# Modulation rows, first units and weight sums of a macaron layer's first FFN moved to other places in the program

### What does this kernel compute?

```python
c_act = silu(c)                                  # one conditioning vector
mod = c_act @ w_mod + b_mod                      # 9 * 1024 numbers: 72 rows of 128
sh1, sc1, g1, sh2, sc2, g2, sh3, sc3, g3 = split(mod, 9)
h = rms_norm(x, norm_ffn1) * (1 + sc1) + sh1
x = x + 0.5 * g1 * ((silu(h @ gate) * (h @ up)) @ down)      # FFN 1, d_ff = 2816
h = rms_norm(x, norm_mix) * (1 + sc2) + sh2
x = x + g2 * token_mixing(h)                     # windowed GQA and latent attention
h = rms_norm(x, norm_ffn2) * (1 + sc3) + sh3
x = x + 0.5 * g3 * FFN2(h)
out = rms_norm(x, norm_final)                    # all f32, 1024 tokens x 1024
```

### Which lines change?

The late modulation rows are spread otherwise: two in the second pair, four in each step of the seven-product phase (two in its last), 20 in the down phase, at the units in `LATE_AT`, into two buffers in place of one. The first pair's gated tiles are multiplied ahead of the sums of h; those sums, one late row and the first split of them come in the second pair. The three gated tiles in `u_out` are written to DRAM ahead of the four sums in `t_out`, under a semaphore of their own. The sums of the halves of `down` (44 of 128x512) are made by GpSimd in place of VectorE, the terms and the loads stand in another order, and the loads for the mixer come later.

```diff
-TERMS = [A11, A12, S2, A22, S3, S1, S4]
+TERMS = [A11, A12, A22, S2, S3, S1, S4]
...
-DOWN_HALVES = (A12, S3, A22)
+DOWN_HALVES = (A12, A22, S3)
...
-WEIGHT_SUMS_AT = {S1: 11, S2: 13, S4: 25, S3: 36}
-WEIGHT_SUMS = [(term, n - at) for n in range(N_DOWN) for term, at in WEIGHT_SUMS_AT.items()
-               if 0 <= n - at < ITERS]
+WEIGHT_SUMS = [(term, f) for kinds in ((S1, S2), (S3, S4)) for f in range(ITERS) for term in kinds]
...
-LATE_IN_PLAIN = 8
+LATE_IN_PLAIN, LATE_IN_STEP = 2, 4
+
+LATE_AT = [4, 5, 7, 8, 10, 11, 15, 16, 18, 19, 20, 21, 26, 27, 51, 52, 53, 54, 55, 56]
+LATE_IN_DOWN = len(LATE_MODS) - len(LATE_AT)
...
+        def late_place(m):
+
+            if m < LATE_IN_DOWN:
+                return late_raw[:], late_landed[0], 16 * (m + 1)
+            j = (m - LATE_IN_DOWN) % 2
+            count = (m - LATE_IN_DOWN) // 2 + 1 + (LATE_IN_DOWN if j == 0 else 0)
+            return proj_raw[:, j, :], late_landed[j], 16 * count
...
+                to, landed, _ = late_place(m)
                 if m == 0:
                     sp.wait_ge(n_lo, NORM_AT[1])
+                elif m < LATE_IN_DOWN:
+                    sp.wait_ge(late_used, m)
                 else:
-                    sp.wait_ge(late_used, m)
-                sp.dma_start(late_raw[:], w_modT[len(EARLY_MODS) + m]).then_inc(late_landed, 16)
+
+                    sp.wait_ge(u_saved, 16 * ITERS)
+                    sp.wait_ge(pair_ready, ITERS)
+                    sp.wait_ge(late_used, m - 1)
+                sp.dma_start(to, w_modT[len(EARLY_MODS) + m]).then_inc(landed, 16)
...
                     if m % 2 == 1:
-                        load_lates(3)
+                        load_lates(LATE_IN_STEP // 2)
...
             for n in range(U_RING, N_DOWN):
                 load_u(n)
-                for _, (what, f) in zip(range(2), halves):
+                for _, (what, f) in zip(range(1), halves):
                     load_down(what, f)
-                if n == 2 * ITERS + 2:
-                    load_mixer_inputs()
+                if n - 3 in LATE_AT:
+                    load_lates(1)
+                if n == max(LATE_AT) + U_RING:
+                    sp.wait_ge(late_used, len(LATE_MODS))
                     for j in range(4):
                         load_proj(j)
+            load_mixer_inputs()
             for j in range(4, N_FIRST - W_KV):
...
             def save_pair(i):
 
+                pool.wait_ge(uf_done, 4 * i + 4)
+                pool.dma_start(u_dram.ap()[i, :, 0:U_KEPT, :], u_out[:, 0:U_KEPT, :]).then_inc(u_saved, 16)
                 pool.wait_ge(pair_ready, i + 1)
-                pool.dma_start(u_dram.ap()[i, :, 0:U_KEPT, :], u_out[:, 0:U_KEPT, :]).then_inc(u_saved, 16)
-                pool.dma_start(u_dram.ap()[i, :, U_KEPT:N_U, :], t_out[:]).then_inc(u_saved, 16)
+                pool.dma_start(u_dram.ap()[i, :, U_KEPT:N_U, :], t_out[:]).then_inc(sums_saved, 16)
...
+            def sum_down_weights():
+
+                def split(term, f):
+                    n = ITERS * TERMS.index(term) + f
+                    pool.wait_ge(lo_split, gate_up_order(down_op(n, 0)) + 1)
+
+                def summed(term, f):
+                    pool.wait_ge(weights_summed, weight_sum(term, f))
+
+                pool.wait_ge(prod_done, GATE_UP_OPERANDS)
+                for f in range(ITERS):
+                    pool.wait_ge(*d_in(A22, f))
+                    pool.wait_ge(*d_in(S3, f))
+                    nc.gpsimd.tensor_tensor(d_tile(S1, f), d_tile(S3, f), d_tile(A22, f), ALU.add
+                                            ).then_inc(weights_summed, 1)
+                    split(A11, f)
+                    summed(S1, f)
+                    nc.gpsimd.tensor_tensor(d11(f), d_tile(S1, f), d11(f), ALU.subtract).then_inc(weights_summed, 1)
+                for f in range(ITERS):
+                    split(A22, f)
+                    summed(S2, f)
+                    nc.gpsimd.tensor_tensor(d_tile(S3, f), d_tile(A22, f), d11(f), ALU.subtract
+                                            ).then_inc(weights_summed, 1)
+                    split(A12, f)
+                    nc.gpsimd.tensor_tensor(d_tile(S4, f), d_tile(A12, f), d11(f), ALU.subtract
+                                            ).then_inc(weights_summed, 1)
...
             def first_step():
-                split_sums(0, None)
                 silu(0, 0)
                 silu(0, 1)
                 silu(0, 2)
                 hi_part(7, (gu_ready, 3))
 
             def second_step():
+                split_sums(0, None)
                 split_sums(1, (gate_used, 1))
                 silu(1, 0)
                 silu(1, 1)
                 op_hi_part(0)
                 op_hi_part(1)
-                split_sums(2, (gu_ready, 4 + 2))
                 silu(1, 2)
                 split_t3()
                 op_hi_part(2)
                 op_hi_part(3)
                 silu(1, 3)
+                split_sums(2, (gu_ready, 4 + 2))
                 op_hi_part(4)
                 op_hi_part(5)
...
-                    act.wait_ge(u_saved, 32 * i)
+                    act.wait_ge(u_saved, 16 * i)
+                    act.wait_ge(pair_ready, i)
...
                 first_lo(KC - 1, everything, KC + 1)
                 lo_part(4)
                 lo_part(5)
-                first_sums()
-                for _ in range(LATE_IN_PLAIN):
-                    late_modulation()
-                split_sums(0)
...
             def second_step():
+                first_sums()
+                late_modulation()
+                split_sums(0)
                 multiply(1, 0, 0, 0)
                 split_sums(1)
                 multiply(1, 0, 1, 1)
                 op_lo_part(0)
                 op_lo_part(1)
-                split_sums(2)
+                late_modulation()
                 multiply(1, 1, 0, 2)
                 for k in range(KH):
                     split_t3(k)
                 op_lo_part(2)
                 op_lo_part(3)
                 multiply(1, 1, 1, 3)
+                split_sums(2)
                 op_lo_part(4)
                 op_lo_part(5)
                 pair_sums(1)
                     op_lo_part(base + p + RING)
                     if p >= 10:
                         result_multiply(i, p - 10)
-                    if p in (2, 3, 5, 9, 10, 12) and i < ITERS - 1:
+                    if p in ((2, 5, 9, 12) if i < ITERS - 1 else (2, 5)):
                         late_modulation()
-                    if p == 2 and i == ITERS - 1:
-                        rest_of_modulation()
                 pair_sums(i)
-
...
             def down_phase():
                 for n in range(AHEAD, N_DOWN):
                     t, late = divmod(n - AHEAD + 1, ITERS)
-                    if t >= 1 and late == 0 and TERMS[t - 1] == S1:
+                    term = TERMS[t - 1] if t >= 1 else None
+                    if late == 0 and term in (A12, S1):
 
                         for s in range(SETS):
-                            added(S1, 0, s)
+                            added(term, 0, s)
                     op_lo_part(down_op(n, 0))
                     op_lo_part(down_op(n, 1))
-                    sum_of_weights(n)
-                    if t >= 1 and late < len(ADDED_TO[TERMS[t - 1]]) and TERMS[t - 1] != S1:
+                    if term in (A11, A22, S2, S3) and late < len(ADDED_TO[term]):
                         for s in range(SETS):
-                            added(TERMS[t - 1], late, s)
-                    if 61 <= n < 65:
-                        proj_lo(n - 61)
+                            added(term, late, s)
+                    if n == AHEAD:
+                        first_gate()
+                    if n in LATE_AT:
+                        late_modulation()
+                    if n == 59:
+                        rest_of_modulation()
+                    if 62 <= n < 66:
+                        proj_lo(n - 62)
```

More of the change, by code:

```diff
@@ L356, in build @@
         eps_ready = sem("eps_ready")
-        sinks_landed = sem("sinks_landed")
         dve_stepped = sem("dve_stepped")
@@ L376, in build @@
         r_copied = sem("r_copied")
-        late_landed = sem("late_landed")
+        late_landed = [sem(f"late_landed{j}") for j in range(2)]
         late_used = sem("late_used")
@@ L402, in build @@
         u_saved = sem("u_saved")
+        sums_saved = sem("sums_saved")
         weights_summed = sem("weights_summed")
@@ L406, in build @@
         x_added = sem("x_added")
-        proj_landed = sem("proj_landed")
         proj_hi_split = sem("proj_hi_split")
         proj_lo_split = sem("proj_lo_split")
-        tab_landed = sem("tab_landed")
+        mixer_landed = sem("mixer_landed")
         line_landed = sem("line_landed")
@@ L534, in proj_in @@
             if j < 4:
-                return proj_landed, 16 * 4
+                return late_landed[1], 16 * (len(LATE_AT) // 2 + 4)
             slot = (j - 2) % RAW
@@ L568, in d11 @@
         def d11(f):
```

(72 more changed lines are left out.)

### What does the profiler show before the change?

The page is one execution under the profiler, slowest core; times in us unless marked ns, Lnnn a source line. Parts: engine busy times, 40 slices in busy tenths (PEclk is TensorE's granted clock), DMA queues, the critical chain, the costliest instruction groups (busy, mean ns, idle before and its releaser), DMA issues.

```text
span 958.8 us, 10741 instructions; the slowest of 8 cores (948.7 to 958.8 us)
## 1 busy us (share of the span) xinstructions
PE 872.6 (91%) x3830; PEld 695.7 (73%) x3830; DVE 677.8 (71%) x979; ACT 410.6 (43%) x661; POOL 165.5 (17%) x128
## 2 busy tenths in 40 slices
PE   7893059999999999999999989999999989989995
PEld 3582048888888778787788878888888875668884
DVE  4998257467767767677676678776788477379975
ACT  5422003334343433434334334445656255378873
POOL 0000025322333234432340000001302200000000
PEclk9997579999999999999999999999999999989998
DMA  8946330345545455454647898333332429349992
GB/s 261 306 124 143 120 142 1 138 144 201 178 167 205 154 207 187 156 191 150 222 155 205 257 277 290 110 99 99 86 97 83 154 72 309 125 117 321 334 326 86
DMA packets 51593, 167.70 MB, mean 175 GB/s; under 512 B 6050, under 2 KB 6226, under 8 KB 49620
## 3 DMA queue, kind: packets, MB, share of 16 engines
q1 hardware_dynamic: 47780, 143.67, 47.8%
q0 software_dynamic: 3760, 23.34, 6.6%
HBM read 146.27 MB, written 22.29 MB: 176 GB/s over the span
## 4 chain that ended last, share of the span: by engine, by line
PE 46%; DMA 23%; DVE 18%; issue 7%; ACT 3%; POOL 3%; SPq 0%; DVEq 0%; POOLq 0%; ACTq 0%
DMA late_raw<-w_modT_in 14%; PE ps L898 10%; PE ps L899 10%; PE ps L900 10%; PE ps L1329 5%; DMA w_raw<-wstream_in 4%; DMA u_raw<-u_dram 3%; DVE late_raw L1864 3%; PE ps L1346 2%; POOL s_sums L856 2%; DVE op_lo L1910 1%; PE ps L922 1%; DMA u_dram<-t_out 1%; PE ps L1266 1%; ACT op_hi L1451 1%
## 5 line engine op out<-in xcount | busy, mean ns | idle before, releaser
L898 PE MATMUL ps<-op_lo,op_hi 128*128 128x512 f32 x308 | 120.8, 392 | 2.7 <-DVE op_lo L1910 2.6
L900 PE MATMUL ps<-op_hi 128*128 128x512 f32 x308 | 119.9, 389 | 0.0
L899 PE MATMUL ps<-op_hi,op_lo 128*128 128x512 f32 x308 | 119.9, 389 | 0.0
L1864 DVE CUSTOM_DVE_ANT_0 late_raw<-late_raw,c_act 128x1024 f32<-128x1024 f32 x56 | 68.7, 1226 | 64.4 <-DMA late_raw<-w_modT_in 64.0
L898 PE MATMUL ps<-h_lo,op_hi 128*128 128x512 f32 x288 | 112.1, 389 | 0.0
L899 PE MATMUL ps<-h_hi,op_lo 128*128 128x512 f32 x288 | 112.0, 389 | 0.0
L900 PE MATMUL ps<-h_hi,op_hi 128*128 128x512 f32 x288 | 112.0, 389 | 0.0
L1910 DVE TENSOR_TENSOR op_lo<-s_sums,op_hi 128x512 fp32r<-128x512 f32 x72 | 67.8, 941 | 59.0 <-ACT op_hi L1451 59.0
L1451 ACT ACTIVATE op_hi<-s_sums 128x512 fp32r<-128x512 f32 x72 | 45.4, 631 | 110.4 <-POOL s_sums L856 58.0
L898 PE MATMUL ps<-t_lo,op_hi 128*128 128x512 f32 x216 | 85.0, 393 | 6.1 <-ACT u_out L1573 6.1
L900 PE MATMUL ps<-t_hi,op_hi 128*128 128x512 f32 x216 | 84.8, 393 | 0.0
(11 more groups left out here) (267 smaller groups left out, 1815.7 us busy)
## 6 DMA issues: line engine op xcount, KB each, us to landing
w_raw<-wstream_in SPq DMA_DIRECT2D x65, 512.0 KB, 4.6
late_raw<-w_modT_in SPq DMA_DIRECT2D x56, 512.0 KB, 3.7
raw_h<-wstream_in SPq DMA_DIRECT2D x51, 512.0 KB, 13.0
u_raw<-u_dram SPq DMA_DIRECT2D x77, 256.0 KB, 2.8
u_dram<-t_out POOLq DMA_DIRECT2D x11, 1024.0 KB, 5.7
d_tiles<-wdown_in SPq DMA_DIRECT2D x40, 256.0 KB, 9.3
u_dram<-u_out POOLq DMA_DIRECT2D x11, 768.0 KB, 3.8
mod_raw<-w_modT_in SPq DMA_DIRECT2D x16, 512.0 KB, 6.9
```

What stands on the lines that cost most here:

```text
L898: pe.matmul(psum, wh, al, start=start, stop=False, **group)
L899: pe.matmul(psum, wl, ah, start=False, stop=False, **group)
L900: return pe.matmul(psum, wh, ah, start=False, stop=stop, **group)
L1864: dve.tensor_tensor_reduce(out=late_raw[:], in0=late_raw[:], in1=c_act[:], scale=1.0, scalar=0.0, op0=ALU.mult, op1=ALU.add, accum_out=mod ...
```

### How fast was the old version?

| | before |
|---|---|
| median of three runs | 970.81 us (956.29 to 971.94) |
| the profiled execution | 960.56 us, span of the slowest core 958.8 us (cores 948.7 to 958.8) |
| TensorE (PE) busy | 872.6 us, 91% |
| VectorE (DVE) busy | 677.8 us, 71% |
| ScalarE (ACT) busy | 410.6 us, 43% |
| GpSimd (POOL) busy | 165.5 us, 17% |
| granted TensorE clock, mean of the cores | 0.964 to 0.968 |
| DMA, mean over the span | 175 GB/s; the highest of 40 slices 334 GB/s |
| 130 to 530 us | the second pair and the seven-product phase |
| about 530 to 745 us | the down phase |

### What happened to the run time?

The edit saved 1.1% of the run time.

The kernel after took 955.83 us, the median of four runs (945.85 to 966.90), against 963.55 us of four runs before (955.62 to 971.94). In two of the four runs after, the profiled one (966.90 us) among them, some cores of one die ran at a lower clock (without these two the times were 945.85 and 945.88 us), so the stages are read on core 2, which was not among those cores and ran in 945.1 us at a mean granted clock of 0.978 (before: 958.8 us at 0.965). The ratio of after to before is 0.9894, with a 95% interval of 0.9852 to 0.9937. The change is a gain of 1.1%, where 915 us, about 5%, had been predicted.

What follows compares the result with a forecast made beforehand. TensorE was taken to bound the kernel almost everywhere, so its idle time counts; 48 + 1.6 + 2 - 2 - 3.5, about 46 us off the profiled 960.6, gave 915 us, range 903 to 930.

Steps and rivals of the forecast that it cites:

- The early part: Second pair: TensorE's 49.2 us wait for VectorE's first gated tile goes, it continues at about 79 us instead of 130: about 48 us less.
- payback: Beside the second pair's matmuls: sums of h, one row and one split share about 44 us; 0 to 4 us of new wait.
- the price of the down phase: Down phase: 20 rows of 1.23 us on VectorE less weight sums, more DMA, GpSimd's sums beside VectorE: 1 to 6 us lost.
- The prediction's way to the other side: Down phase: late-landing rows delay low parts, GpSimd's sums fall behind; 0.6 us longer per each of 77 units, ending at 960 us.
- The start at the lower clock after the long pause: After the long pause: 12 matmuls took 4.33 us at granted clock 0.58 against some 2.7 at full clock; 1.6 us back.
- The waits for written and reread tiles early in the down phase: Down phase at 552 to 570 us: TensorE's 2.6 us idle for written and reread tiles should shrink.

### Why was the prediction wrong?

**The early part was right in its mechanism, and its payback was not.** It was predicted that TensorE's wait of 49.2 us, for gated tiles that stood behind the sums of h and eight late rows in VectorE's program, would go, and that 0 to 4 us of new waits would be paid back: together about 48 us. The long wait is gone, and the seven-product phase starts 45.2 us earlier on core 2. But the payback was 16 us: a wait of 4.0 us, and from 129 to 150 us 38 matmuls where 93 would fit. It was taken that the weights of the second pair are split by 76 us; two of its four tiles were not, and the load of the last one ended only at 93.7 us. VectorE sat idle 10.1 us for it, with the sums of h behind it in its program. That the payback cost so little in the end was luck: outside this corner TensorE lost nothing more in the seven-product phase, where it had lost about 9 us before (351.8 us for 1,512 matmuls, which are 343 us at 0.227 us; 6.1 us of it were waits for ScalarE's copies), and no term of the prediction counted on that. Up to the start of the down phase 42.4 us were gained. With six late rows per step in place of four the seven-product phase took 368.1 us in place of 354.4 on core 2.

**The step that failed is the price of the down phase.** For 20 rows of 1.23 us on VectorE, less the weight sums, "more DMA there, and GpSimd's sums beside VectorE: 1 to 6 us lost" had been predicted, and 3.5 us stood in the sum. It lost 30.5 us (215.3 to 245.8 us on core 2), and that is where two thirds of the gain of 45 us went. The prediction's way to the other side, rows that land late and GpSimd's sums that fall behind, at 0.6 us for each of the 77 units, came near the size of the loss per unit (0.7 us beside GpSimd's sums) but not the mechanism: most of the loss came from VectorE being slowed, in the units beside the sums.

**The main cause: GpSimd's weight sums slow VectorE's low parts, from 0.68 to 1.78 us.** A low part is what VectorE computes of each operand before TensorE can multiply it. While both engines run, they alternate, one instruction each per 1.70 us. TensorE needs two low parts per unit of 2.72 us and gets them in 3.4. Taking 44 sums, 30 us of work, off VectorE made its remaining low parts 41.8 us longer. With 33 of these sums cut to 8 of 512 columns, and the rest of the kernel as it was, the down phase fell from 245.8 to 226.2 us. With only the weight sums given back to VectorE it fell to 228.9 us and the kernel to 930.4 us, 0.9685 of the time before. With that kernel and 44 sums on GpSimd that nothing uses, the down phase was 256.9 us and the kernel took 962.0 us, so it is the running beside one another that costs, not a late result. The Trainium skill states in "SBUF — State Buffer", section "Who interferes with whom", that a VectorE instruction with two inputs in SBUF contends with a GpSimd instruction that reads SBUF. By that rule, the trace agrees: the low parts have two inputs in SBUF and went from 0.68 to 1.78 us.

The sign stood in the page of before:

```profile
L1910 DVE TENSOR_TENSOR op_lo<-s_sums,op_hi 128x512 fp32r<-128x512 f32 x72 | 67.8, 941 | 59.0 <-ACT op_hi L1451 59.0
...
L1910 DVE TENSOR_TENSOR op_lo<-d_tiles,op_hi 128x512 fp32r<-128x512 f32 x69 | 48.7, 706 | 38.2 <-ACT op_hi L1451 37.9
```

The low parts of weight sums in the seven-product phase, about half of them made beside GpSimd's instructions, had a mean of 941 ns, and those of the down phase, with GpSimd nearly at rest, 706 ns, at the same shape. The prediction weighed VectorE by its busy share, 78%, and took 30 us of sums off it as a relief. The right sum would have been: 44 sums of GpSimd, each delaying VectorE by about 1 us, in a stretch where VectorE had 22% of slack.

**The late rows** of the down phase cost 12.0 us: with them alone cut to 16 of 1,024 columns it took 233.8 us. With the weight sums cut short too they cost 7.1 us (226.2 to 219.1). The two causes aggravate each other, as both take VectorE's time in the same phase. The prediction's sum had the rows' time on VectorE but not the waits for their landings: VectorE sat idle 17.3 us before them. The first row alone made TensorE wait 3.9 us, as the low parts stood behind it; that wait was still there with the weight sums given back to VectorE (4.1 us) and gone with the rows cut short. VectorE's row, core 2 after:

```profile
499.34 1.23 DVE L1913 CUSTOM_DVE_ANT_0 proj_raw<-proj_raw,c_act 128x1024 f32<-128x1024 f32 x1 [7.35 <-DMA proj_raw<-w_modT_in]
```

**The term order** was not priced at all. Two terms that accumulate in the same banks now follow one another, so TensorE waits until VectorE has added the first of them to `x`: 6.7 us in the kernel after. With sums and rows both cut short the down phase still took 219.1 us, 3.8 more than before; this wait, then 3.1 us, and 14 matmuls at the lower of the two clock levels behind it cost 6 us. No run changed the order alone.

**Small terms.** The start at the lower clock after the long pause is gone, as was predicted (1.6 us), but new waits brought others: two groups of 12 matmuls 0.43 us apart between 129 and 150 us, and in the down phase TensorE was busy 223.8 us against 212.7 with the same matmuls. The waits for written and reread tiles early in the down phase, 0.6 and 2.0 us before, were expected to shrink and are gone; the 3.9 us for the first late row stand in their place.

### What carries over to other kernels?

Elementwise work with two inputs in SBUF isn't free on an idle GpSimd: where VectorE is the engine that feeds TensorE, it can cost VectorE more than it takes off (here 41.8 us for 30). Before anything is moved, compare in the profile before the mean of one and the same VectorE instruction with and without GpSimd beside it. And such a sum is to be made per stage: count the instructions that VectorE owes to one unit of TensorE's work, at the duration that they will have there.

### What was not expected of the hardware?

- Not every VectorE instruction is slowed by GpSimd. The additions to `x`, which read one input from PSUM and one from SBUF, took as long beside GpSimd's sums (four in 2.71 us, core 2 after) as without (four in 2.72 us, core 2 before).

```profile
591.81 1.78 DVE L1964 TENSOR_TENSOR op_lo<-u_raw,op_hi 128x512 fp32r<-128x512 f32 x1
593.52 2.71 DVE L2117 SCALAR_TENSOR_TENSOR x<-ps,gate_v,x 128x512 f32<-128x512 f32 x4
```

```profile
563.84 2.72 DVE L2066 SCALAR_TENSOR_TENSOR x<-ps,gate_v,x 128x512 f32<-128x512 f32 x4
```

The same section of that page of the Trainium skill ("SBUF — State Buffer") says that a VectorE instruction with at most one input in SBUF, outside its faster modes with two ports, does not contend with GpSimd; this row agrees, 0.68 us each.

- GpSimd is slowed in turn: its sums took 1.29 and 1.27 us beside these additions and 1.74 us beside low parts. It can also be the only one that is slowed: at 109.1 us of core 2 after, VectorE made sums of h with both inputs in SBUF, one behind the other, at 0.68 us each, and the sum that GpSimd started among them took 6.35 us by the profile (the next one started 6.3 us after it) in place of 1.27.
- A wait of TensorE can cost more than its length. With rows and weight sums cut short, a pause of 3.1 us was followed by about 6 us of matmuls at 0.43 us, the granted clock at the lower of its two levels (1.2 GHz), where they take 3.2 us at the upper one, so that 3.1 us of idle cost 6.
